# Attention slots a step deeper with the masks read from PSUM, one merged layer norm statistic, and a reordered opening and end

**Profiler page.** The page is one execution under the profiler, slowest core; times in us unless marked ns, Lnnn a source line. Parts: engine busy times, 40 slices in busy tenths (PEclk is TensorE's granted clock), DMA queues, the critical chain, the costliest instruction groups (busy, mean ns, idle before and its releaser), DMA issues.

```text
span 1771.7 us, 26992 instructions; the slowest of 8 cores (1759.2 to 1771.7 us)
## 1 busy us (share of the span) xinstructions
PE 1636.1 (92%) x9060; PEld 748.9 (42%) x9060; DVE 670.1 (38%) x1115; ACT 593.9 (34%) x1334; POOL 512.4 (29%) x642
## 2 busy tenths in 40 slices
PE   6899999898878899999999999989997989999997
PEld 2445555443333344444444444443333434444443
DVE  2332214455556543212224321155455654321113
ACT  3312112355456643111322211135446663311111
POOL 1000023345633534000230001344572453400022
PEclk9899999899999999999999999999999999999998
DMA  9353333476746569643349443358675657564343
GB/s 179 56 95 67 50 61 67 80 163 133 138 84 109 94 116 188 114 78 55 58 71 201 87 69 58 55 98 173 137 139 95 107 96 120 95 106 73 52 72 103
DMA packets 75764, 176.78 MB, mean 100 GB/s; under 512 B 9712, under 2 KB 30448, under 8 KB 75632
## 3 DMA queue, kind: packets, MB, share of 16 engines
q0 software_dynamic: 41328, 134.43, 46.2%
q1 hardware_dynamic: 33616, 39.55, 8.3%
q10 hardware_dynamic: 688, 1.09, 0.3%
HBM read 296.60 MB, written 12.85 MB: 175 GB/s over the span
## 4 chain that ended last, share of the span: by engine, by line
PE 78%; DVE 7%; issue 5%; ACT 4%; DMA 3%; POOL 2%; DVEq 0%; ACTq 0%; POOLq 0%; SPq 0%
PE pj L676 48%; PE pj L711 16%; PE pj L823 4%; PE pj L750 3%; PE pj L832 3%; DVE xn L1001 2%; DMA wt<-wall 2%; POOL P L1217 1%; DVE S L1120 1%; PE pt_ps L769 1%; PE pv_ps L786 1%; ACT PT L934 1%; PE sc_ps L804 1%; PE pj L734 1%; DVE tmp L1061 1%
## 5 line engine op out<-in xcount | busy, mean ns | idle before, releaser
L676 PE MATMUL pj<-xn,wt 128*128 128x512 bf16 (+1 forms) x4656 | 971.4, 368 | 36.0 <-DVE tmp L1061 18.5
L676 PEld LDWEIGHTS pj<-xn,wt 128*128 128x128 bf16 x4656 | 437.9, 99 | 555.9 <-issue 93.7
L711 PE MATMUL pj<-H,wt 128*128 128x512 bf16 (+1 forms) x1584 | 316.5, 361 | 0.0
L1008 DVE TENSOR_TENSOR H<-tmp,pj 128x512 bf16<-128x512 f32 (+1 forms) x198 | 127.3, 643 | 464.1 <-PE pj L676 428.7
L868 ACT ACTIVATE tmp<-pj 128x512 f32<-128x512 f32 (+1 forms) x198 | 110.8, 561 | 459.1 <-PE pj L676 458.8
L1152 POOL DMA_DIRECT2D wt<-wall x204 | 113.5, 557 | 521.2 <-PE pj L676 451.1
L711 PEld LDWEIGHTS pj<-H,wt 128*128 128x128 bf16 x1584 | 147.5, 98 | 166.9 <-issue 2.3
L1169 POOL TENSOR_TENSOR acc<-acc,tmp 128x512 f32<-128x512 f32 x84 | 107.6, 1281 | 217.3 <-ACT tmp L879 211.7
L879 ACT ACTIVATE tmp<-X 128x512 f32<-128x512 f32 x84 | 52.7, 629 | 256.3 <-DVE X L1020 256.3
L1217 POOL TENSOR_TENSOR P<-S,sm 128x512 bf16<-128x512 f32 x64 | 67.0, 1046 | 181.4 <-DVE sm L1129 172.8
L946 ACT ACTIVATE S<-S,sm 128x129 f32<-128x129 f32 x256 | 99.3, 396 | 0.0
(11 more groups left out here) (117 smaller groups left out, 1232.8 us busy)
## 6 DMA issues: line engine op xcount, KB each, us to landing
wt<-wall POOLq DMA_DIRECT2D x204, 512.0 KB, 6.3
wt<-wd POOLq DMA_DIRECT2D x64, 352.0 KB, 4.7
RR<-ush SPq DMA_DIRECT2D x128, 135.0 KB, 5.9
outT<-X SPq DMA_DIRECT2D x32, 256.0 KB, 4.1
XS<-xt SPq DMA_DIRECT2D x14, 512.0 KB, 14.7
wt<-w POOLq DMA_DIRECT2D x16, 256.0 KB, 5.4
ush<-uT SPq DMA_DIRECT2D x32, 128.0 KB, 3.9
XS<-xt ACTq DMA_DIRECT2D x2, 512.0 KB, 9.2
```

Source lines behind the costliest of these rows:

```text
L676: i = mm(out[:, 0:n], lhsT=w[:, kc, sub * 128:sub * 128 + 128], rhs=xn[:, kc, c0:c0 + n], start=kc == 0, stop=kc == 7)
L711: i = mm(ps_pj(s)[:, 0:n], lhsT=d_view(block, g)[:, j, :], rhs=H[:, fc, c0:c0 + n], start=fc == 0, stop=fc == NFC - 1)
L1008: tt(out=H[:, fc, c0:c0 + n], in0=tmp[P.tmp.slot[s]][:, 0:n], in1=ps_pj(s + ("u",))[:, 0:n], op=ALU.mult).then_inc(*done("h", s))
```

**Starting point.**

| | before |
|---|---|
| time, median of 3 runs | 1773.23 us (1771.91 to 1788.19) |
| profiled execution | 1772.85 us |
| span of the slowest core | 1771.7 us |
| TensorE (PE) busy | 1636.1 us, 92% |
| VectorE (DVE) busy | 670.1 us, 38% |
| ScalarE (ACT) busy | 593.9 us, 34% |
| GpSimd (POOL) busy | 512.4 us, 29% |
| granted TensorE clock | 0.972 of full speed, mean |
| chain that ended last | PE 78%, DVE 7%, issue 5%, ACT 4%, DMA 3%, POOL 2% |

**Task.**

```python
x = x + 0.5 * swiglu(rmsnorm(x, ffn1_norm), w_gate, w_up, w_down)      # D_FF = 2816
h = rmsnorm(x, mix_norm)
glu_a, glu_b, q, k, v, g_conv, g_attn = split(h @ w_in)               # D = 1024
u = causal_depthwise_conv(glu_a * sigmoid(glu_b), dw_w, dw_b)         # width 31
conv_out = silu(layernorm(u, ln_g, ln_b)) @ w_proj                    # norm over channels
q, k = rope(q), rope(k)                                               # 16 heads, 4 kv heads of 64
p = exp(scores - m); probs = p / (sum(p) + exp(sink - m))             # window 128, per-head sinks
attn_out = (probs @ v) @ w_o
merged = sigmoid(g_conv + b1) * conv_out + sigmoid(g_attn + b2) * attn_out
x = x + merged @ w_out
x = x + 0.5 * swiglu(rmsnorm(x, ffn2_norm), ...)
out = rmsnorm(x, final_norm)
```

**Patch.** A slot is now two steps, `at` (TensorE, ScalarE, and GpSimd's sink column) and `am` (VectorE, and GpSimd's division), and `am` stands right behind its `at`. Transposes and masks are of unit k-3, the product with V of k-4. ScalarE no longer copies the transposes to SBUF: VectorE multiplies them by the masks out of PSUM. ScalarE does the four exponentials of k-1 before the score copy of k, not behind it. The slots start behind the second tile's first projections. The channel sums of both layer norms are one step `ls` in the attention banks, and the last operation of each is a step `lb`, some gates later. Gates, projections and norms are reordered around it. In the opening, odd squares go to VectorE, and the halo's and the second tile's norm stand between matmuls. The last tile's last two down projections and its final norm are done in two halves of 256 columns. The diff is cut: the bookkeeping (`Plan`) that mirrors these edits is left out.

```diff
 def cols_of(l):
 
-    return (T, HALO) if l == "h" else (l * NT, NT)
+    if l == "h":
+        return T, HALO
+    if l in ("1a", "1b"):
+        return NT + (NT // 2 if l == "1b" else 0), NT // 2
+    return l * NT, NT
...
 def mixer_line(g):
 
-    line = [("pace", PACE_A)]
+    line = [("pace", None)]
...
         if k == 0:
-            line += second
+            line += second + [("pace", PACE_A)]
...
-    line += q_pair(g, 2, 1, [("ga", g, 0, 0)])
+    a2, b2, r2, s2 = q_pair(g, 2, 1)
+    a3, b3, r3, s3 = q_pair(g, 3, 1)
     ga, la = [("ga", g, dc, 0) for dc in range(8)], [("la", g, cc, 0) for cc in range(8)]
-    a, b, ra, rb = q_pair(g, 3, 1)
-    line += [("pace", None), ("ls", g, 0), ga[1], ("ls", g, 1), ga[2], ga[3], la[0], ga[4], la[1], a, la[2], b, la[3], ra, ga[5], la[4]]
-    line += [rb, la[5], ga[6], la[6], la[7], ga[7], ("pace", PACE_D)]
+    line += [a2, b2, r2, a3, s2, b3, r3, ga[0], s3, ("pace", None), ("ls", g), ga[1], ga[2], ("lb", g), ga[3]]
+    line += [la[0], la[1], ga[4], la[2], ga[5], la[3], la[4], ga[6], la[5], la[6], ga[7], la[7], ("pace", PACE_D)]
     line += [("pa", g, dc, 0) for dc in range(8)] + [("units", 16), ("pace", None)]
     both = gated("b", g, 0)
     line += spread(both[:8], [("la", g, cc, 1) for cc in range(8)]) + [("pace", PACE_D)] + both[8:]
-    line += [("wo", g, dc, 0) for dc in range(8)]
-    line += [("ga", g, 0, 1), ("ga", g, 1, 1), ("nm", "n3", g, 0)]
-    line += spread([("ga", g, dc, 1) for dc in range(2, 8)], norm("n3", g, 0, 4))
-    line += [("pa", g, dc, 1) for dc in range(8)]
+    line += [("ga", g, 0, 1), ("ga", g, 1, 1)] + [("wo", g, dc, 0) for dc in range(8)]
+    line += [("ga", g, 2, 1), ("ga", g, 3, 1), ("nm", "n3", g, 0)]
+    line += spread([("ga", g, dc, 1) for dc in range(4, 8)], norm("n3", g, 0, 4))
+    line += [("pa", g, dc, 1) for dc in range(8)] + gated("b", g, 1)[:AHEAD]
     return line
...
     st, k, credit, pace, have = [], 0, 0.0, None, []
+
+    def slot():
+        nonlocal k
+        st.extend([("at", g, k), ("am", g, k)])
+        k += 1
...
-                k += 1
+            while k < x[1] + 4:
+                slot()
             continue
+        if x[0] == "ls":
+
+            while k > 4 and k % 2:
+                slot()
...
+        if pace and credit >= pace and k < NU + 4 and (k >= NU or needs(g, k) in have[:-2]):
+            slot()
+            credit = min(credit - pace, pace)
+    while k < NU + 4:
+        slot()
+    return st
...
+    n1h, n11 = norm("n1", 0, "h"), norm("n1", 0, 1, 4)
     for fc in range(NW):
         add(("gu", 0, 0, fc, 0))
-        if fc >= 2:
-            st += squares(0, "h", 2 * fc - 4) + squares(0, "h", 2 * fc - 3)
-    st += norm("n1", 0, "h")
+        if 2 <= fc < 5:
+            for c in range(4 * (fc - 2), min(4 * (fc - 1), 10)):
+                st += squares(0, "h", c)
+        if fc == 4:
+            st += n1h[:1]
+        if fc == 5:
+            st += n1h[1:]
+    st += squares(0, 1, 0) + squares(0, 1, 1) + squares(0, 1, 2) + squares(0, 1, 3)
     for fc in range(NW):
         add(("gu", 0, 0, fc, "h"))
-        if fc >= 2:
-            st += squares(0, 1, 2 * fc - 4) + squares(0, 1, 2 * fc - 3)
-    st += norm("n1", 0, 1)
+        if fc < 3:
+            st += squares(0, 1, 2 * fc + 4) + squares(0, 1, 2 * fc + 5)
+        if fc == 2:
+            st += n11[:1]
+        if fc > 2:
+            st += n11[fc - 2:fc - 1]
...
-        st += gated("b", g, 1)
+
+        st += gated("b", g, 1)[AHEAD:] + [("gu", g, 1, 0, 0)]
         st += [("wo", g, dc, 1) for dc in range(8)]
-
-        st += [("gu", g, 1, 0, 0), ("gu", g, 1, 1, 0), ("nm", "n3", g, 1)] + norm("n3", g, 1, 2)[:1]
-        st += spread([("gu", g, 1, fc, 0) for fc in range(2, 5)], norm("n3", g, 1, 2)[1:])
-        st += [("gu", g, 1, fc, 1) for fc in range(5)]
+        n3 = norm("n3", g, 1, 2)
+        st += [("gu", g, 1, 1, 0), ("nm", "n3", g, 1)] + n3[:2] + [("gu", g, 1, 2, 0)] + n3[2:]
+        st += [("gu", g, 1, fc, 1) for fc in range(3)]
...
-            st += [("nm", "n4", g, 1)] + norm("n4", g, 1)
+
+            n0, na, nb = norm("n4", g, 0, 4), norm("n4", g, "1a", 2), norm("n4", g, "1b")
+            st += n0[1:2] + [("dn", g, 1, 6, "1a")] + n0[2:3] + [("dn", g, 1, 7, "1a")] + n0[3:4] + [("dn", g, 1, 6, "1b")] + n0[4:]
+            st += [("nm", "n4", g, "1a")] + na[:2] + [("dn", g, 1, 7, "1b")] + na[2:] + [("nm", "n4", g, "1b")] + nb
...
+        def ps_ls(l, k):
+
+            return sc_ps[:, k - 1, :] if l == 0 else (pt_ps, pv_ps)[k - 1][:]
...
                 elif kind == "ls":
-                    g, l = s[1:]
-                    free(P.pj, s + (1,))
-                    E.wait_ge("a1", at["a1", ("cv", g, 7, l)])
-                    mm(ps_pj(s + (1,))[:, :], lhsT=onesf[:], rhs=a1[l][:], start=True, stop=True).then_inc(*done("mm", s + (1,)))
-                    free(P.pj, s + (2,))
-                    E.wait_ge("a2", at["a2", ("cv", g, 7, l)])
...
                 elif kind == "at":
                     g, k = s[1:]
-                    if 0 <= k - 2 < NU:
-                        tr, sc = ("tr", g, k - 2), ("sc", g, k - 2)
+                    if 0 <= k - 3 < NU:
+                        tr, sc = ("tr", g, k - 3), ("sc", g, k - 3)
                         E.wait_ge("c_ident", 16)
                         free(P.ptb, tr)
                         E.wait_ge("pn", at["pn", sc])
...
-                    if 0 <= k - 3 < NU:
-                        u = k - 3
+                    if 0 <= k - 4 < NU:
+                        u = k - 4
...
-                if kind == "sa":
+                if kind == "sa" and s[3] % 2 == 0:
...
                 elif kind == "ls":
-                    l = s[2]
-                    m = tmp[P.tmp.slot[s]][:]
-                    free(P.tmp, s)
-                    E.wait_ge("mm", at["mm", s + (1,)])
-                    A(out=m, in_=ps_pj(s + (1,))[:, :], func=AF.Square, scale=1.0 / D).then_inc(*done("lm", s))
-                    E.wait_ge("lv", at["lv", s])
-                    A(out=m, in_=m, func=AF.Ln, bias=misc[:, 3:4]).then_inc(*done("rs0", s))
-                    E.wait_ge("rs0", at["rs0", s])
-                    A(out=a2[l][:], in_=m, func=AF.Exp, scale=-0.5).then_inc(*done("lr", s))
+                    m = [tmp[P.tmp.slot[s + (l,)]][:] for l in range(G)]
+                    for l in range(G):
+                        free(P.tmp, s + (l,))
+                        E.wait_ge("mm", at["mm", s + (l, 1)])
+                        A(out=m[l], in_=ps_ls(l, 1), func=AF.Square, scale=1.0 / D).then_inc(*done("lm", s + (l,)))
+                    for l in range(G):
+                        E.wait_ge("lv", at["lv", s + (l,)])
+                        A(out=m[l], in_=m[l], func=AF.Ln, bias=misc[:, 3:4]).then_inc(*done("rs0", s + (l,)))
+                        E.wait_ge("rs0", at["rs0", s + (l,)])
+                        A(out=a2[l][:], in_=m[l], func=AF.Exp, scale=-0.5).then_inc(*done("lr", s + (l,)))
...
                 elif kind == "at":
                     g, k = s[1:]
-                    if 0 <= k - 2 < NU:
-                        tr = ("tr", g, k - 2)
-                        E.wait_ge("mm", at["mm", tr])
-                        free(P.pt, tr)
-                        A(out=PT[:], in_=pt_ps[:].bitcast(BF16)[:, 0:512], func=AF.Copy).then_inc(*done("pc", tr))
-                    if k < NU and not (g == 0 and unit(k)[0] == 0):
-                        sc = ("sc", g, k)
-                        E.wait_ge("mm", at["mm", sc])
-                        free(P.s, sc)
-                        A(out=S[P.s.slot[sc]][:, :, 0:128].rearrange("p (e i) s -> p e i s", e=2), in_=sc_v[:, :, :, 0, :],
-                          func=AF.Copy).then_inc(*done("ss", sc))
                     if 0 <= k - 1 < NU:
                         sc = ("sc", g, k - 1)
                         sl, m = S[P.s.slot[sc]], sm[P.sm.slot[sc]]
@@ -945,9 +991,15 @@
                         for h in range(4):
                             A(out=sl[:, h, 0:129], in_=sl[:, h, 0:129], func=AF.Exp, bias=m[:, 0, h:h + 1],
                               accum_out=m[:, 1, h:h + 1]).then_inc(*done("ex", sc + (h,)))
-                    if 0 <= k - 3 < NU and k % 2 == 0:
-                        pv = ("pv", g, k - 3)
-                        bl, gp, ip = unit(k - 3)
+                    if k < NU and not (g == 0 and unit(k)[0] == 0):
...
+                    if 0 <= k - 4 < NU and k % 2:
+                        pv = ("pv", g, k - 4)
+                        bl, gp, ip = unit(k - 4)
                         c = gp * 4 + 2 * ip
                         E.wait_ge("mm", at["mm", pv])
...
-                if kind == "nx":
+                if kind == "sa" and s[3] % 2:
+                    g, l, c = s[1:]
+                    x = "xh0" if l == "h" else f"x{l}{c // 2}"
+                    free(P.sq, s)
+                    E.wait_ge(x, at[x, ("x", g, l)])
```

(137 more changed lines are left out.)

44 lines of the change are left out of this document (25 added, 19 removed).

**Predicted.** The prediction took TensorE, busy 92% of the span, as the bound, with attention slots acting inside the mixer. Its terms, -28 - 8 - 8 - 5 - 6 + 8 = -47 us, gave 1726 us, 1696 to 1760 in 8 of 10 cases.

**After the run.** About level: a run takes 0.4% more time than it did.

The changed kernel took 1778.33 us (median of 6 runs, 1777.21 to 1779.29); the ratio to the kernel before is 1.004, with a 95% interval of 1.0022 to 1.0057. The profiled execution was 1777.3 us long on its slowest core. In some executions the cores of one die ran at a lower granted clock and took up to 11% longer (1975.17 us for the kernel before); the medians here are of all executions, the ratios leave these out.

What follows compares the result with a forecast made beforehand.

Steps and rivals of the forecast that it cites:

- the term for this hold: VectorE held each slot behind four exponentials and the score copy: 8 us cost through the bank ring, longer drain included.
- The way in which the time might end on the other side: VectorE loses 1.5 us before conv and rotary evictions in all 64 slots, TensorE waiting: near 1814 us; slower 6%.
- The transposes' wait: Attention slots: asking for normalised probabilities' transposes one slot later takes 28 of 34.8 us off the path.
- The merged layer norm: Merging both layer norms, with sums in the attention banks, frees the four-bank ring where TensorE waits: 8 us gain.
- The opening: Halo's and second tile's norms run behind matmuls instead of between them, in a stretch with 7.6 us idle: 8 us gain.
- The end: Halving the last tile shortens the closing chain, where 13.4 of 32 us are idle: some 5 us gain.
- The clock: With fewer TensorE gaps the granted clock falls less often, being 1.00 wherever TensorE is fully busy: 6 us gain.
- The masks read from PSUM: VectorE reads transposes from PSUM, two operations at about 0.69 us instead of 0.76 us for both: 0.6 us more in 64 slots.

**Why the prediction was wrong.**

Forecast were 1726 us, from 55 us of gains and 8 us of costs; measured were 1778.33 us, slower than the 1773.53 us of the kernel before beside it.

**The main cause.** The change won 12.6 us outside the mixer and lost 22.3 us in it (means of the eight cores), because its new order of steps puts more attention slots where they stop TensorE. Each slot's vector part stands directly behind its matmuls, so VectorE stops there until ScalarE has done four exponentials and the score copy. In 11 of 72 slots, where the old order has 6, the next thing that VectorE owes is a rotary operation that releases one of the four projection banks, and TensorE stops for it, up to 5.2 us at a time. With the vector part moved behind the next step in those 11 slots alone, the kernel took 1731.58 us, 46.8 us less than the changed kernel; with it moved in all slots, 1730.96 us. TensorE's waits for the rotary operation went from 59.5 us to 30.6 us with the 11 moved, and the mean granted clock of the slowest core from 0.967 to 0.978.

**The step that failed** is the term for this hold. The forecast saw it, as VectorE held behind the exponentials in front of rotary and convolution evictions, and put 8 us on it and on the drain of the slots together. It measured 47 us of medians (43 to 50 us by the ratios). No row stood behind the 8 us; what counted was the position, which slots have the release of a bank that is already full right behind them. That could be counted in the step list beforehand, 11 against 6, since the same change reordered the mixer, among other things by moving the last query pair of the second tile in front of the layer norm. The sum has no term at all for this new order. With the vector part directly behind the matmuls it costs 31 to 32 us in the two stretches with a mixer, whichever slot is used (1252.3 us for 1220.0 with the old slot, 1242.3 us for 1211.3 with the new one). The way in which the time might end on the other side named this mechanism, but with an equal 1.5 us in all 64 slots and a total near 1814 us; it acts in few slots with up to 5 us each.

**The transposes' wait** for the probabilities, 34.8 us, was to lose 28 us. It went altogether; 3.4 us of waits at the transposes are left, for VectorE's masks. With the new slot alone in the old order, vector part directly behind the matmuls, the kernel took 1760.88 us, 0.74% under the kernel before; with the vector part a step later there, 1737.44 us, 1.74% under it, or 31 us. The mechanism was right; the 31 us aren't this wait alone, as the rotary waits fell there as well, from 39.7 us to 37.1 us.

**The merged layer norm** was to gain 8 us through the bank ring. Its matmuls waited 6.6 + 3.3 us for projection banks before and wait 7.0 us for the attention banks after, so the wait was mostly exchanged. The forecast read its 18.5 us as what the merger would free, but those are waits for the rotary operation, which the merger leaves as it is. With the new layer norm step, order, opening and end but the old slot, the kernel took 1789.55 us, 0.94% slower than before. No run changed the layer norm alone, so its own share stays open; no gain of it shows.

**The opening** was to give 8 us: the first down projection began at 209.9 us in place of 216.2. As a mean of all eight cores that is 5.7 us (214.0 to 208.3), and runs with the old opening had 213.2 and 215.0 us. **The end** was to give 5 us: from the first matmul of the last down projection to the end it took 90.0 us in place of 92.2. Both have the right sign, and less size.

**The clock** was to give 6 us back. It fell: the slowest core's mean is 0.967, not 0.972, and in the stretch from 450 to 500 us it is 0.86, not 0.93. In the mixer the stretches with the lowest clock are mostly those with the most idle time of TensorE, so a wait is paid for twice: as idle time, and in the matmuls near it. With the vector part moved in the 11 slots TensorE's rotary waits fell by 28.9 us and the span by 47.9 us (1777.3 to 1729.4): 27.8 us less idle time, and 20.1 us less busy time for the same number of recorded matmuls (1629.3 to 1609.2).

**The masks read from PSUM** were priced at 0.6 us a slot more for VectorE. They cost nothing: the median of one operation is 415 ns out of PSUM and was 425 ns out of SBUF, and all 128 took 47.9 us, not 64.2, as some of the old ones were stretched while GpSimd worked (last section). The forecast took the price of f32 reads of PSUM, 0.69 us, for a bf16 read. The Trainium skill, "VectorE: DVE Perf Modes", section "Why PSUM operands drop a tier", says that a PSUM operand caps an operation at the mode that packs two bf16 elements into one read, and fp32 at one element; by that rule, the trace agrees, with 415 ns for the bf16 multiply and 0.69 us for an f32 operation out of PSUM over the same 512 columns.

**The exponentials ahead of the score copy** are 16 us of the 47: with the copy put back in front the kernel took 1762.3 us. VectorE's wait for the copy fell from 87.9 us to 37.0 us, and TensorE still waited 44.8 us for the rotary operation at the two lines where it had waited 56.6 us. So most of the cost is where the hold stands, and not ScalarE's order within it.

**What to carry to other kernels.**

Before work that waits for another engine is put into an in-order engine's list, look at what stands right behind it there. If that releases a PSUM bank whose matmuls are already done, TensorE soon stops for it; if the matmuls come later, the hold costs little. Here 11 places made 43 to 47 us, while 71.0 us of VectorE's holds elsewhere cost some 7 us. A reordering is priced by counting such places before and after it, even if the work that waits is old: the kernel before held VectorE nearly as long (73.6 us), and the new order, which raised the count from 6 to 11, cost 31 to 32 us with either slot. With the vector part one step later, the two orders differ by 5.6 us in the mixer, less than the 6.7 us between the medians of the kernel before beside the two runs.

**What the runs showed of the hardware that was not expected.**

A bf16 multiply of 128x512 on VectorE took 415 ns with one input in PSUM, no more than with both in SBUF (425 ns). With both in SBUF some took far longer, up to 1.49 us in the kernel before and 2.15 us in the run with the old slot; out of PSUM none of the 128 took over 426 ns.

The traces show what the long ones have in common. The two multiplies of a slot took over 1 us in 17 of the 64 slots of the kernel before. A GpSimd tensor operation was running during each of these 17, and during none of the other 47 (one was overlapped by 0.04 us). In the changed kernel such an operation was running during 32 of the 64 pairs, and the longest pair took 0.76 us. One pair of the kernel before, and one of the changed kernel:

```profile
441.84 1.26 POOL L1202 TENSOR_TENSOR acc<-acc,tmp 128x512 f32<-128x512 f32 x1
...
442.04 1.68 DVE L1103 TENSOR_TENSOR TM<-PT,masks_sb 128x512 bf16<-128x512 bf16 x2 [1.93 <-ACT PT L934]
```

```profile
457.31 1.28 POOL L1250 TENSOR_TENSOR qa<-tmp,tmp 128x512 bf16<-128x512 f32 x1
...
457.93 0.75 DVE L1164 TENSOR_TENSOR TM<-pt_ps,masks_sb 128x512 bf16<-128x512 bf16 x2
```

So here the multiply with both inputs in SBUF was stretched whenever a GpSimd tensor operation ran beside it, and the one with an input in PSUM was not. That the one causes the other was not tried.
